# Latent attention: one transposed copy per query tile, the rotary part read from its accumulator, and angle work gathered in fewer turns

**Profiler page.** One profiled execution on the slowest core, in us unless ns is written; L12 is line 12 of the kernel. 1 busy time (PEld: TensorE's weight loads), 2 busy tenths in 40 slices (PEclk: granted clock), 3 DMA queues, 4 the chain that ended last, 5 costly groups with the idle time before them and its releaser, 6 DMA issues.

```text
span 2382.3 us, 29287 instructions
## 1 busy us (share of the span) xinstructions
PE 2221.1 (93%) x12028; PEld 1770.9 (74%) x12028; DVE 1215.3 (51%) x1607; ACT 588.7 (25%) x1059; POOL 1214.8 (51%) x690
## 2 busy tenths in 40 slices
PE   4899999799999999989999998999999899999888
PEld 2677777678888877767888887777677678878766
DVE  5566666667465564545322226677632354454233
ACT  3334333222111123432302113223311130111113
POOL 1422332147777674225666665544455466656542
PEclk8999999899999999999999999999999999999989
DMA  7323221235464542104333333222233233333221
GB/s 228 98 63 91 88 63 54 63 111 194 151 203 150 194 142 63 49 27 128 102 95 96 96 94 89 80 71 63 62 97 89 63 108 96 97 89 98 76 84 62
DMA packets 361696, 236.20 MB, mean 99 GB/s; under 512 B 11126, under 2 KB 346204, under 8 KB 361436
## 3 DMA queue, kind: packets, MB, share of 16 engines
q1 hardware_dynamic: 360732, 230.40, 32.3%
q10 hardware_dynamic: 832, 3.93, 0.4%
HBM read 232.21 MB, written 2.10 MB: 98 GB/s over the span
## 4 chain that ended last, share of the span: by engine, by line
PE 85%; DVE 8%; ACT 2%; issue 2%; DMA 2%; POOL 1%; SPq 0%; ACTq 0%; DVEq 0%; POOLq 0%
PE bank L494 16%; PE bank L496 16%; PE bank L495 16%; PE bank L513 5%; PE bank L515 5%; PE bank L514 5%; PE bank L705 3%; PE bank L1148 1%; PE bank L538 1%; DMA WIDE<-in_ada_t 1%; PE bank L1138 1%; PE bank L530 1%; DVE A L2136 1%; PE bank L531 1%; PE bank L532 1%
## 5 line engine op out<-in xcount | busy, mean ns | idle before, releaser
L456 POOL TENSOR_SCALAR wH<-stage 128x1024 fp32r<-128x1024 f32 (+3 forms) x342 | 382.3, 1118 | 1111.4 <-PE bank L515 360.8
L458 POOL TENSOR_TENSOR wL<-stage,wH 128x1024 fp32r<-128x1024 f32 (+3 forms) x342 | 833.7, 2438 | 28.5
L494 PE MATMUL bank<-hH,wH 128*128 128x512 f32 x944 | 369.2, 391 | 0.7 <-DVE A L1768 0.3
L496 PE MATMUL bank<-hH,wL 128*128 128x512 f32 x944 | 367.5, 389 | 0.0
L495 PE MATMUL bank<-hL,wH 128*128 128x512 f32 x944 | 367.3, 389 | 0.0
L494 PE MATMUL bank<-RA,wH 128*128 128x512 f32 (+1 forms) x884 | 322.5, 365 | 14.1 <-DVE A L1768 13.8
L495 PE MATMUL bank<-RA,wH 128*128 128x512 f32 (+1 forms) x884 | 320.6, 363 | 0.0
L496 PE MATMUL bank<-RA,wL 128*128 128x512 f32 (+1 forms) x884 | 320.2, 362 | 0.0
L513 PE MATMUL bank<-hH,wH 128*128 128x512 f32 x544 | 238.4, 438 | 2.2 <-ACT A L1342 2.2
L515 PE MATMUL bank<-hH,wL 128*128 128x512 f32 x544 | 213.4, 392 | 0.0
L514 PE MATMUL bank<-hL,wH 128*128 128x512 f32 x544 | 212.9, 391 | 0.0
(11 more groups left out here) (346 smaller groups left out, 3195.0 us busy)
## 6 DMA issues: line engine op xcount, KB each, us to landing
WIDE<-in_ada_t SPq DMA_DIRECT2D x48, 1024.0 KB, 5.9
stage<-in_ffn_w_gate SPq DMA_DIRECT2D x44, 512.0 KB, 3.8
stage<-in_ffn_w_up SPq DMA_DIRECT2D x44, 512.0 KB, 3.8
stage<-in_gdn_w_in SPq DMA_DIRECT2D x32, 512.0 KB, 4.0
stage<-in_ffn_w_down SPq DMA_DIRECT2D x32, 512.0 KB, 3.8
stage<-in_c_wkv SPq DMA_DIRECT2D x32, 512.0 KB, 3.9
stage<-in_o_w_in SPq DMA_DIRECT2D x32, 512.0 KB, 4.0
stage<-in_e_w_in SPq DMA_DIRECT2D x26, 512.0 KB, 3.8
```

The costliest lines, as they stand in the source:

```text
L456: pool.tensor_scalar(high[:, 0:n], raw[:, 0:n], 1.0, 0.0, ALU.mult, ALU.add).then_inc(w_high, 1)
L458: pool.tensor_tensor(low[:, 0:n], raw[:, 0:n], high[:, 0:n].bitcast(F32), ALU.subtract).then_inc(w_split, 1)
L494: pe.matmul(bank[:, 0:n], h[:, k, c], xh[:, k, :], start=first and k == 0, stop=False)
L496: mm = pe.matmul(bank[:, 0:n], l[:, k, c], xh[:, k, :], start=False, stop=last and k == kc - 1)
```

**Timings so far.**

- median of 3 runs: 2384.06 us (2373.3 to 2387.67)
- the profiled execution's own time: 2384.06 us
- its span: 2382.3 us
- mean granted TensorE clock: 0.973
- TensorE matmul busy: 2221.1 us (93%)
- VectorE busy: 1215.3 us (51%)
- ScalarE busy: 588.7 us (25%)
- GpSimd busy: 1214.8 us (51%)

**Task.**

```python
def causal_mla_attention(q_nope, q_rope, k_nope, k_rope, v):
    ...
        s = (jnp.einsum("bqhd,bkhd->bhqk", qn_b, k_nope)
             + jnp.einsum("bqhd,bkd->bhqk", qr_b, k_rope)).astype(jnp.float32) * scale
    ...

# in the block
    inv_freq = ROPE_THETA ** (-jnp.arange(0, MLA_ROPE, 2, dtype=jnp.float32) / MLA_ROPE)
    ang = positions.astype(jnp.float32)[..., None] * inv_freq
    cos = jnp.cos(ang).astype(x.dtype)
    sin = jnp.sin(ang).astype(x.dtype)
    ...
    q_rope = apply_rope(q_rope, cos[:, :, None, :], sin[:, :, None, :])
```

**Change tried.** In the latent attention, both heads of a pair are transposed and copied as one operation each, with one semaphore count in place of two. The rotary part of the queries is no longer copied to `yt` by ScalarE; VectorE rotates it from its bank, between the maximum and the scaling of the third tile, and adds the two halves after the scaling. The output projection's steps in the last pair stand at other places. The angle work of the first feed-forward layer is done in 7 turns of its second part in place of 19 turns, and the sine and its sign follow earlier in the third part.

```diff
--- before.py
+++ after.py
@@ -884,25 +884,25 @@
                 n = u % TT + 1
                 pe.wait_ge(l_pn, u + 1)
                 if u:
-                    pe.wait_ge(l_pt, 2 * u)
-                for hh in range(2):
-                    turn_over(B56[:, hh, :], [l_prob[u % 2][:, hh, b * P:(b + 1) * P] for b in range(n)]).then_inc(l_tr, 1)
+                    pe.wait_ge(l_pt, u)
+                turn_over(B56[:].rearrange("p a c -> p (a c)"), [l_prob[u % 2][:, hh, b * P:(b + 1) * P]
+                                                                 for hh in range(2) for b in range(n)]).then_inc(l_tr, 1)
 
             def latent_values(u):
 
                 i, t = divmod(u, TT)
                 c, n = slice(t * P, (t + 1) * P), t + 1
+                pe.wait_ge(l_pt, u + 1)
                 if t == 0:
                     for item in (5, 6):
                         b, uses = latent_use(i, item)
                         free(b, uses + 1)
                     pe.wait_ge(y_ready, 8 + 2 * i)
                 for hh in range(2):
-                    pe.wait_ge(l_pt, 2 * u + hh + 1)
                     for b in range(n):
                         mm = pe.matmul((B7, SS)[hh][:, c], vt[i % 2][:, b, hh * P:(hh + 1) * P],
                                        l_pT[u % 2][:, (hh * n + b) * P:(hh * n + b + 1) * P], start=b == 0, stop=b == n - 1)
-                    mm.then_inc(l_pv, 1)
+                mm.then_inc(l_pv, 1)
 
             def latent_pair(i):
 
@@ -915,7 +915,7 @@
                             n = ((2, 0), (3, 2), (3, 2), (3, 2))[t][part]
                             latent(i + 1, range(at, at + n))
                         else:
-                            n = ((0, 1), (0, 1), (0, 1), (0, 1))[t][part]
+                            n = ((0, 0), (1, 0), (1, 0), (1, 1))[t][part]
                             for k in range(at, at + n):
                                 out_step("mla_out", k, k, 8 + k + 1)
                         at += n
@@ -1292,7 +1292,7 @@
                         copy_sum(0, s0 + i * 2, A[:, 0], ACT.Silu)
                         act.wait_ge(taken[1], u0 + i + 2)
                         act.activation(uH[:, i, :], A[:, 1], ACT.Copy).then_inc(sil_ready, 1)
-                        if f == 0 and part == 2 and i == 4:
+                        if f == 0 and part == 2 and i == 0:
                             act.wait_ge(m["ang"], 2)
                             act.activation(rope_sin, A[:, 2], ACT.Sin).then_inc(m["sin"], 1)
                             act.activation(rope_cos, A[:, 3], ACT.Sin, scale=-1.0, bias=float(np.pi / 2)).then_inc(m["sin"], 1)
@@ -1471,16 +1471,12 @@
                 b, s = latent_use(i, item)[0], SLAB0["mla"] + i * 3
                 if item < 2:
                     out = qn[i % 2][:, item]
-                elif item == 2:
-                    out = yt[:]
                 elif item < 5:
                     out = kn[i % 2][:, item - 3]
                 else:
                     out = vt[i % 2][:, 2 * (item - 5):2 * (item - 4)].rearrange("p b c -> p (b c)")
-                if item in (1, 2, 6):
-                    if item == 2 and i:
-                        act.wait_ge(m["q"], i)
-                    copy_sum(b, s + (0, 0, 1, 0, 0, 0, 2)[item], out)
+                if item in (1, 6):
+                    copy_sum(b, s + item // 3, out)
                 else:
                     copy_sum(b, i * 4 + max(item - 2, 0), out, wait=m["part"])
 
@@ -1489,7 +1485,7 @@
                 n = (u % TT + 1) * P
                 act.wait_ge(l_nm, u + 1)
                 if u >= 2:
-                    act.wait_ge(l_tr, 2 * u - 2)
+                    act.wait_ge(l_tr, u - 1)
                 for hh in range(2):
                     ins = act.activation(l_prob[u % 2][:, hh, 0:n], B34[:, hh, 0:n], ACT.Exp, scale=(128 + 64) ** -0.5,
                                          bias=enm[:, u % 2, hh:hh + 1], accum_out=ers[:, u % 2, hh:hh + 1])
@@ -1497,20 +1493,19 @@
 
             def latent_copy(u):
 
-                n = (u % TT + 1) * P
+                n = 2 * (u % TT + 1) * P
+                act.wait_ge(l_tr, u + 1)
                 if u >= 2:
-                    act.wait_ge(l_pv, 2 * u - 2)
+                    act.wait_ge(l_pv, u - 1)
+                act.activation(l_pT[u % 2][:, 0:n], B56[:].rearrange("p a c -> p (a c)")[:, 0:n], ACT.Copy).then_inc(l_pt, 1)
+
+            def latent_y(i):
+
+                act.wait_ge(l_pv, i * TT + TT)
                 for hh in range(2):
-                    act.wait_ge(l_tr, 2 * u + hh + 1)
-                    act.activation(l_pT[u % 2][:, hh * n:(hh + 1) * n], B56[:, hh, 0:n], ACT.Copy).then_inc(l_pt, 1)
-
-            def latent_y(i):
-
-                for hh in range(2):
-                    act.wait_ge(l_pv, 2 * (i * TT + TT - 1) + hh + 1)
                     high_y(8, i * 2 + hh, (B7, SS)[hh][:])
 
-            for item in range(7):
+            for item in (0, 1, 3, 4, 5, 6):
                 latent_out(0, item)
             for i in range(0, 4):
                 u = i * TT
@@ -1525,8 +1520,6 @@
                 if i < 3:
                     latent_out(i + 1, 1)
                 latent_exp(u + 2)
-                if i < 3:
-                    latent_out(i + 1, 2)
                 latent_copy(u + 1)
                 if i < 3:
                     latent_out(i + 1, 3)
@@ -1785,26 +1778,34 @@
 
             def angle(n):
 
-                ang, turns, magic = A[:, 2], A[:, 3], 1.5 * 2 ** 23 * (8192.0 if n < 9 else 1.0)
-                own.settle()
+                ang, turns, magic = A[:, 2], A[:, 3], 1.5 * 2 ** 23 * (8192.0 if n < 3 else 1.0)
+                pieces = pieces_of(TWO_PI)
+
+                def less(piece):
+                    own.settle()
+                    own(dve.scalar_tensor_tensor(out=ang, in0=turns, scalar=-piece, in1=ang, op0=ALU.mult, op1=ALU.add))
+
                 if n == 0:
                     dve.wait_ge(wide_in, 16)
                     own(dve.tensor_copy(ang, A[:, 11].bitcast(I32)))
-                elif n == 1:
+                    own.settle()
                     own(dve.tensor_scalar(ang, ang, cols2[:, 0:1], None, ALU.mult))
-                elif n in (2, 9):
+                elif n in (1, 3):
+                    own.settle()
                     own(dve.tensor_scalar(turns, ang, float(1 / TWO_PI), magic, ALU.mult, ALU.add))
-                elif n in (3, 10):
+                    own.settle()
                     own(dve.tensor_scalar(turns, turns, magic, None, ALU.subtract))
-                elif n < 16:
-                    piece = pieces_of(TWO_PI)[(n - 4) % 7]
-                    own(dve.scalar_tensor_tensor(out=ang, in0=turns, scalar=-piece, in1=ang, op0=ALU.mult, op1=ALU.add))
-                elif n == 16:
+                    less(pieces[0])
+                elif n in (2, 4):
+                    for piece in pieces[1:]:
+                        less(piece)
+                elif n == 5:
+                    own.settle()
                     dve.tensor_scalar(ang, ang, 3.1415925, -3.1415925, ALU.min, ALU.max).then_inc(m["ang"], 1)
-                elif n == 17:
+                elif n == 6:
                     dve.wait_ge(m["ang"], 1)
                     own(dve.tensor_scalar(turns, ang, -1.0, None, ALU.mult))
-                elif n == 18:
+                    own.settle()
                     dve.tensor_tensor(turns, turns, ang, ALU.max).then_inc(m["ang"], 1)
 
             def ffn(f):
@@ -1821,9 +1822,9 @@
                         dve.wait_ge(sil_ready, done)
                         dve.tensor_tensor(uL[:, i, :], A[:, 1], uH[:, i, :].bitcast(F32), ALU.subtract).then_inc(u_ready, 1)
                         dve.wait_ge(u_ready, done)
-                        if f == 0 and 1 <= k0 + i < 20:
-                            angle(k0 + i - 1)
-                        if f == 0 and part == 2 and i == n - 1:
+                        if f == 0 and part == 1:
+                            angle(i)
+                        if f == 0 and part == 2 and i == 1:
                             dve.wait_ge(m["sin"], 2)
                             own(dve.tensor_scalar(rope_sin, rope_sin, cols2[:, 1:2], None, ALU.mult))
                         if f == 1 and part == 0 and 3 <= i < 7:
@@ -2075,10 +2076,15 @@
 
             def latent_rotate(i):
 
+                b = latent_use(i, 2)[0]
+                dve.wait_ge(slab_done, SLAB0["mla"] + i * 3 + 2)
+                rotate(qr[i % 2], tb[:, 0, :], acc[b], rope_cos, rope_sin, 32, lambda ins: ins.then_inc(taken[b], 1))
+
+            def latent_rotated(i):
+
                 b, uses = latent_use(i, 2)
+                own.settle()
                 dve.wait_ge(taken[b], uses + 2)
-                rotate(qr[i % 2], tb[:, 0, :], yt, rope_cos, rope_sin, 32, own)
-                own.settle()
                 dve.tensor_tensor(qr[i % 2], qr[i % 2], tb[:, 0, :], ALU.add).then_inc(m["q"], 1)
 
             def latent_max(u):
@@ -2102,13 +2108,16 @@
```

(5 more changed lines are left out.)

**After the run.** New time over old: 1.0085, so slower.

The change made the kernel slower. It took 2399.43 us (median of 9 runs, 2389.23 to 2407.85), against 2380.07 us before (9 runs, 2373.3 to 2387.67). The ratio is 1.0085, with a 95% interval of 1.0064 to 1.0106; taken from 2380.07 us that is 20 us, between 15 and 25. The profiled execution has a span of 2398.3 us, and a mean granted TensorE clock of 0.971 where it was 0.973.

What follows compares the result with a forecast made beforehand. TensorE was taken to bound the kernel, busy over nine tenths of the span. Bank +5 and +2 us, merging +2, 4 back, angle work zero: +5 us on 2384 us, so 2389 us, range 2376 to 2399.

Steps and rivals of the forecast that it cites:

- The rotation holds the bank: Latent attention: VectorE's rotation frees the bank some 1.7 us later in three heads, +5 us, and once earlier, +2 us.
- Later waits absorb part of it: Latent attention: ScalarE's one operation less per head and later waits of up to 1.7 us take 4 us back.
- Merging the copies costs 2 us, and moving the output steps changes no sum: Latent attention: merged transposed copy ends six waits later, +0.3 us each, +2 us; moved output projection steps, zero.
- The angle work slips by little: First feed-forward layer: seven turns with 3 to 4 us of angle work slip little, given 2.1 us idle each; zero.
- The strongest way to a slower time: Seven angle turns: VectorE falls behind, queued weights come late, TensorE waits 3 to 4 us per turn; about 2412 us.

**Why the prediction was wrong.**

The forecast was 2389 us, +5 us, with a range to 2399; the kernel took 2399.43 us, +20 us by the ratio of 1.0085.

**The main cause.** Most of the loss, 14.6 of the 22.3 us that the profile has behind the attention, comes from the attention edits. Their largest piece is that VectorE's rotation keeps an accumulator bank for 3.5 us where ScalarE's copy kept it for 0.60 us, so that TensorE waits 7.6 us in four pieces. With the copy put back on ScalarE the kernel took 2389.98 us (ratio 1.0048 to the kernel before), and with one VectorE copy that frees the bank early 2392.43 us (ratio 1.0038, against 2382.71 us on its chip), and both had none of these waits. The second cause is the gathered angle work, 7.5 us in the profile. With the angle work alone put back the kernel took 2394.37 us (ratio 1.0065). With both the angle work and the copy put back, 2377.62 us were measured against 2378.04 for the kernel before (ratio 1.0017, with 1.00 inside its interval). So by the timed runs the rotation costs 0.37% with the angle work gathered, where the two intervals just touch, and 0.48% with it spread, where they lie apart.

**Step by step.**

- *The rotation holds the bank some 1.7 us longer three times (for three of the four pairs of heads) and about 2 us once, +7 us.* Right in mechanism and size. The four waits were 2.24, 1.77, 1.79 and 1.79 us.
- *Later waits absorb part of it, 4 us back.* This step failed. Between kernels with and without the long hold, the lag at equal clock differs by 6 us of the 7.6 waited, so at most 1.6 us came back. The waits say the same of two kernels that both have the angle work put back and differ by the rotation alone: with the long hold the waits for the transposed copy are 8.2 us in six pieces and the one for the scores 2.1 us, and without it 9.4 us in seven pieces and 1.8 us, so 0.9 us came back. One wait of 1.72 us vanished, the one behind it grew by 0.45 us, and the other five stayed as they were. Why they stayed is not shown; a likely reason is that the scores come late together with all that follows from them.
- *Merging the copies costs 2 us, and moving the output steps changes no sum.* The first part was near; the second failed. With only these two edits left, TensorE's waits grew by 3.6 us. The place that lost its output step got a wait of 1.93 us where it had none, and the place that got one more won only 1.1 us, so 0.8 us are the moved steps'. Two edits, of which one was priced and the other set to zero, cost 3.9 us. No run parts them.
- *The angle work slips by little, zero.* This step failed, and it is the largest miss. I took the slack as an average, 46.0 us over 22 turns, and the work as 3 to 4 us in a turn. But the slack is uneven: the turn that starts its product at 695.02 us before had none, as four modulation sums precede it. And the work was mis-sized: four of the multiply-adds took 6.40 and 5.67 us. One takes 0.69 us where GpSimd is idle (687.80 us, in its pause up to 688.96), and 1.6 us in the mean of the four beside GpSimd's splits. The ten of them took 1324 ns in the mean over the whole stretch, and 910 ns before.
- *The strongest way to a slower time: weights behind modulation loads come late, and TensorE waits 3 to 4 us per turn.* The mechanism was the right one, but it struck once, 4.13 us, and not seven times. With the next turn's weights queued ahead of the modulation loads, the lag behind that part fell from 8.5 to 4.3 us, and TensorE then waited 2.1 us for the bank that the late VectorE held. So the queue is one half and the late VectorE itself the other.
- *No term for the clock.* After the wait of 4.13 us products started 0.43 us apart in place of 0.23 for some 5 us (granted clock 0.55 in that window, a mixture of the levels 1.2 and 2.4 GHz), which cost 2.7 us. In the attention the missing clock was 5.2 us, where the kernel before had none, and that is an upper estimate: the waits of the two kernels with the angle work put back, which differ by the rotation alone, explain 6.7 us of the 10.7 us between them, which leaves 4.0 us for the clock, where the windows miss 5.1. So some 7 to 8 us stand in no sum of waits.

The measured terms give the lag: 4.6 us of waits and 2.7 us of clock at the angle work, then 6 us for the bank, 3.5 us for merging and moving, and 5.2 us of clock in the attention, 22.0 us, where 22.3 were measured. The clock's part differs between traces with the same waits: the kernel with the weights queued first had the same waits in the attention and missed only 1.7 us of clock. Two kernels without the long hold, one with the angle work gathered and one with it spread, had the same waits too, and missed 3.4 us and nothing. So what brought the lower clock in the attention stays open, and the 5.2 us can't be laid to the rotation.

Two pages of the Trainium skill bear on this. "TensorE: Matmul & The Clock Gate", under "What's actually happening", says that the default state is throttled and activity releases it, with two levels of 1.2 and 2.4 GHz. This trace agrees as to two levels, with 0.43 us between products after the wait and 0.23 us before it. "GPSIMD Engine Reference" says in its specifications that GpSimd shares its SBUF interfaces with VectorE, and that VectorE instructions with two SBUF inputs meet contention there. The trace agrees: the multiply-add on two SBUF tensors took 0.69 us alone and 1.6 us in the mean beside GpSimd, while the product with one input in a bank took 0.68 or 0.69 us in every turn. That no run took GpSimd's work away leaves this link argued from the timeline, not shown by an experiment.

What stays open: by the timed runs the angle work costs 0.20% with the rotation as changed (1.0085 against 1.0065) and 0.31% with the copy on ScalarE (1.0048 against 1.0017), and by the traces 0.3%; the intervals of each pair overlap, and the runs can't tell how much it is.

**What to carry to other kernels.**

An operation saved on an engine with time to spare is no gain if its replacement reads the same accumulator bank for longer: price the change by how long the bank is held, and by what TensorE wants from it next. Read slack turn by turn and not as a mean, and look at what stands behind a waiting load in the same queue. A wait on TensorE can be followed by products at half speed, as the one of 4.13 us was here, so a change that adds waits can cost more than their sum.

**What I had not expected of the hardware.**

- The same VectorE multiply-add on 128x512 took 0.69 us at 687.80 us and 1.6 us in the mean (6.40 us for four) from 699.84 us on, beside GpSimd's splits.
- A single TensorE wait of 4.13 us was followed by some 5 us with products 0.43 us apart. In the attention waits of only 1.8 to 2.2 us, between stretches of work, stood beside windows with a granted clock of 0.83 to 0.88; but the same waits in another kernel (weights queued first) came with one such window and not four, and two other kernels with equal waits (the copy on ScalarE, with the angle work gathered or spread) missed 3.4 us of clock and nothing.
